# VectorE splits three late weight pieces of a hybrid retention and attention layer that GpSimd split

### Which function is being tuned?

```python
def retention_branch(q_flat, k, v, gate_flat, log_gamma, states):
    ...
    o = rms_norm(o_f + o_b)
    return o.reshape(B, L, RET_V_W).astype(gate_flat.dtype) * jax.nn.silu(gate_flat)

def merge_branches(y_ret, y_att, mg_ret, mg_att, w_o_ret, w_o_att, w_out):
    y = jax.nn.sigmoid(mg_ret) * (y_ret @ w_o_ret) + jax.nn.sigmoid(mg_att) * (y_att @ w_o_att)
    return y @ w_out

def trunk_layer(...):
    ...
    out = merge_branches(y_ret, y_att, mg_ret, mg_att, w_o_ret, w_o_att, w_out)
    x_new = x + gate[:, None] * out
```

### What does the change do?

Pieces 13, 16 and 19 leave `POOL_LO`, so GpSimd's list no longer has them and `wait_lo` counts them among VectorE's. VectorE's list gets them: 13 right behind 12, 16 between 15 and 17, with 15 moved ahead of `low_y(3)`, and 19 behind 18.

```diff
-           | {n for n in range(N_RG + 2, N_WV) if (n - N_RG) % 2} | {N_WV + n for n in (2, 5, 10, 13, 16, 19)})
+           | {n for n in range(N_RG + 2, N_WV) if (n - N_RG) % 2} | {N_WV + n for n in (2, 5, 10)})
...
             norm_y(3)
-            low_late(12)
+            low_late(12, 13)
             low_y(2)
             gate_y(3)
-            low_late(14)
+            low_late(14, 15)
             low_y(3)
-            low_late(15, 17)
+            low_late(16, 17)
...
             low_z(0)
             low_z(1)
-            low_late(18)
+            low_late(18, 19)
```

### What did one profiled run look like?

The page is one execution under the profiler, slowest core; times in us unless marked ns, Lnnn a source line. Parts: engine busy times, 40 slices in busy tenths (PEclk is TensorE's granted clock), DMA queues, the critical chain, the costliest instruction groups (busy, mean ns, idle before and its releaser), DMA issues.

```text
span 491.6 us, 5106 instructions; the slowest of 8 cores (480.3 to 491.6 us)
## 1 busy us (share of the span) xinstructions
PE 443.2 (90%) x1972; PEld 339.9 (69%) x1972; DVE 256.4 (52%) x267; ACT 278.1 (57%) x380; POOL 202.7 (41%) x110
## 2 busy tenths in 40 slices
PE   1986997989999999999677999999999999998776
PEld 0111566767888888888466888978788887786554
DVE  0245546452345334145876377548684244566982
ACT  2794775561434342238688768739835554576730
POOL 0005210042675465000825564619967683303704
PEclk9998599799999999999979899999999999999899
DMA  6999269551433421289956434666465566999811
GB/s 195 308 315 345 96 218 307 182 212 43 156 120 107 141 106 65 86 249 299 261 213 218 171 104 179 232 170 256 149 201 184 165 245 256 281 311 337 324 73 44
DMA packets 22644, 97.39 MB, mean 198 GB/s; under 512 B 2646, under 2 KB 6616, under 8 KB 13658
## 3 DMA queue, kind: packets, MB, share of 16 engines
q1 hardware_dynamic: 21600, 96.42, 58.3%
q10 hardware_dynamic: 1020, 0.64, 0.5%
HBM read 88.67 MB, written 8.39 MB: 197 GB/s over the span
## 4 chain that ended last, share of the span: by engine, by line
PE 52%; DMA 16%; ACT 9%; DVE 7%; issue 7%; POOL 6%; POOLq 1%; SPq 1%; ACTq 0%
PE ps L1342 35%; DMA w_raw<-stream_dram 10%; PE ps L1610 9%; DMA ada<-ada_dram 5%; ACT w_hi L631 4%; DVE w_lo L983 4%; PE ps L1354 3%; POOL w_lo L556 3%; PE ps L1385 3%; PE ps L1376 2%; DMA hn_raw<-h_rows 2%; ACT soft L853 1%; POOLq L141 1%; POOL hn_lo L618 1%; DVE ada_rows L1040 1%
## 5 line engine op out<-in xcount | busy, mean ns | idle before, releaser
L556 POOL TENSOR_TENSOR w_lo<-w_raw,w_hi 128x2048 fp32r<-128x2048 f32 x22 | 105.2, 4783 | 129.7 <-ACT w_hi L631 129.7
L631 ACT CAST w_hi<-w_raw 128x2048 fp32r<-128x2048 f32 x62 | 118.1, 1912 | 42.8 <-DMA w_raw<-stream_dram 42.7
L983 DVE TENSOR_TENSOR w_lo<-w_raw,w_hi 128x2048 fp32r<-128x2048 f32 x40 | 113.9, 2859 | 36.3 <-ACT w_hi L631 36.2
L1342 PE MATMUL ps<-w_hi,own_hi 128*128 128x512 f32 x120 | 50.3, 420 | 5.4 <-DVE w_lo L983 4.6
L1342 PE MATMUL ps<-w_hi,own_lo 128*128 128x512 f32 x120 | 48.5, 404 | 0.0
L1342 PE MATMUL ps<-w_lo,own_hi 128*128 128x512 f32 x120 | 48.5, 404 | 0.0
L618 POOL TENSOR_TENSOR hn_lo<-hn_raw,hn_hi 128x512 fp32r<-128x512 f32 x20 | 34.7, 1759 | 22.8 <-ACT hn_hi L912 22.8
L562 POOL TENSOR_TENSOR xh<-xh,mod_rows 128x1024 f32<-128x1024 f32 x9 | 21.5, 2386 | 48.3 <-DVE xh L1023 33.4
L1385 PE MATMUL ps<-ada,vec_cols 128*2 128x512 f32 x64 | 29.7, 625 | 12.2 <-DMA ada<-ada_dram 12.2
L1342 PEld LDWEIGHTS ps<-w_hi,own_hi 128*128 128x128 f32 x120 | 23.7, 197 | 14.1 <-DVE w_lo L983 5.9
L1610 PE MATMUL ps<-p_hi,hn_hi 128*128 128x512 f32 x80 | 31.1, 389 | 0.0
(11 more groups left out here) (217 smaller groups left out, 948.5 us busy)
## 6 DMA issues: line engine op xcount, KB each, us to landing
w_raw<-stream_dram SPq DMA_DIRECT2D x62, 1024.0 KB, 7.4
ada<-ada_dram SPq DMA_DIRECT2D x8, 1024.0 KB, 20.1
xh<-tokens_dram SPq DMA_DIRECT2D x10, 512.0 KB, 4.1
h_rows<-xh SPq DMA_DIRECT2D x10, 512.0 KB, 2.7
hn_raw<-h_rows SPq DMA_DIRECT2D x20, 256.0 KB, 3.4
kv_rows<-kvst SPq DMA_DIRECT2D x10, 256.0 KB, 2.2
k_raw<-kv_rows SPq DMA_DIRECT2D x1, 1280.0 KB, 7.8
v_raw<-kv_rows SPq DMA_DIRECT2D x1, 1280.0 KB, 12.0
```

The source lines that it names most:

```text
L556: pool.tensor_tensor(w[SLOT[n]][1][:], w_raw(n), w[SLOT[n]][0][:].bitcast(F32), ALU.subtract).then_inc(w_lo_pool, 1)
L631: act.copy(w[SLOT[n]][0][:], w_raw(n)).then_inc(w_hi, 1)
L983: dve.tensor_tensor(w[SLOT[n]][1][:], w_raw(n), w[SLOT[n]][0][:].bitcast(F32), ALU.subtract).then_inc(w_lo_dve, 1)
L1342: ins = pe.matmul(out, stat[a], mov[b], start=start and k == 0 and i == 0, stop=stop and k == len(terms) - 1 and i == 2)
```

### What were the times without the change?

| what | value |
|---|---|
| time, median of 3 runs | 495.88 us (493.78 to 495.96) |
| time of the profiled execution | 493.43 us |
| its span, slowest core (core 7) | 491.6 us |
| spans of the 8 cores | 480.3 to 491.6 us |
| TensorE busy | 443.2 us (90%) |
| VectorE busy | 256.4 us (52%) |
| ScalarE busy | 278.1 us (57%) |
| GpSimd busy | 202.7 us (41%) |

### What did the forecast say?

The prediction took the end to be set by a chain alternating between TensorE and the splits feeding it. Its terms summed to 2.5 to 3.2 us less; it took 2.7 us, giving 493.2 us, range 491.2 to 495.4.

### Faster or slower?

Run time went down by 0.62%.

| what | before | after |
|---|---|---|
| time, median of 10 runs each | 494.14 us | 491.8 us |
| ratio, 95% interval | | 0.9938 (0.9909 to 0.9966) |
| time of the profiled execution | 493.43 us | 490.2 us |
| its span, slowest core | 491.6 us | 488.0 us |
| VectorE's splits: count, busy, mean | 40, 113.9 us, 2859 ns | 43, 114.8 us, 2687 ns |

The medians hold some executions in which a whole die ran at a lower clock; the ratio leaves them out. The kernel is 0.62% faster, some 3.1 us (0.0062 times 494.14). With more runs the kernel before stands at 494.14 us, 1.7 us under the first median.

A forecast was written before the change was run, and what follows sets the result against it.

The forecast's parts named there:

- the sum: On the slowest core, the earlier output projection and the ended wait for piece 19 give 2.5 to 3.2 us less.
- VectorE's splits are slow because GpSimd splits beside them: VectorE's splits: without GpSimd beside them, 2.6 us goes on piece 14 and 3.9 us on 15 and 17.
- The rival: VectorE's splits are slowed by weight transfers, so three more cost some 4 us, 500 us in all; chance of slower 0.07.
- piece 13 delays the turn of head 3: Piece 13 on VectorE delays low_y(2) and gate_y(3) by 2.3 us, moving TensorE's turn from 457.36 to about 459.7.
- the 24 products for pieces 12 and 13: TensorE's products after its turn end near 466; the first channel half ends near 468.6, the second at 471.3 us.
- the output projection starts 2.6 us earlier: Output projection on the slowest core: starts about 2.6 us earlier than at 475.98, with merge(1) at 471.3, not 473.86.
- The forecast for core 0: Core 0, read in the same way as the slowest core, gains 2 to 2.5 us.
- VectorE has piece 19 in time: VectorE has piece 19 near 480.5, TensorE wants it at 481 or later, so 0.19 us of idle time goes.
- the end of the wait for piece 15: TensorE's idle time of 2.98 us before piece 15 goes, as pieces 14 and 15 are split by 464.3.

### Why the size came out near the forecast although a step of the sum failed

The prediction gave 493.2 us against 495.88 us, 0.54% less, with a range of 491.2 to 495.4 us. The kernel got 0.62% faster (0.34 to 0.91%), from 494.14 us to 491.8 us over ten runs each; the profiled execution took 490.2 us, which is below the range. The direction and the cause were right. That the size came so near was in part luck, as the points below show.

The main cause of the measured gain is the end of the contention between GpSimd's split of piece 16 and VectorE's splits of 15 and 17. An instruction of one of these engines that reads two tensors of 128x2048 from SBUF stands still until the other's is done: VectorE's 2.29 us became 6.43 us, of which the last 2.15 us came after the end of GpSimd's. With piece 16 alone moved to VectorE the kernel took 0.9935 (0.9908 to 0.9963) of the time before, as much as with all three moved (0.9938), and its last stretch, from VectorE's last reciprocal to the last sum, fell from 38.5 us to 34.8 us (medians of the eight cores). With two useless GpSimd subtractions set beside the changed kernel all of the gain went: 1.0039 (1.0013 to 1.0064), the stretch at 39.4 us.

Point by point:

- That VectorE's splits are slow because GpSimd splits beside them, and fall to 2.29 us: right. Pairs took 4.48 us after the change, and 7.89 and 7.29 us with GpSimd kept busy.
- The rival, that the weight transfers slow them and the time rises to 500 us: wrong. VectorE split 12 and 13 in 4.49 us while the DMA share of the stretch was 0.95 to 1.02.
- That piece 13 delays the turn of head 3 (TensorE transposes the last gated head, and the products for pieces 12 to 15 follow) by 2.3 us: right in size. The turn came 7.68 us after the last reciprocal, not 5.49 us.
- That the 24 products for pieces 12 and 13 then end near 466 us, the second channel half at 471.3 us, and that the output projection starts 2.6 us earlier: this is the step that failed. It priced all products behind the turn at the pace of the full clock, 227 ns each. On core 7 the 48 products took 12.55 us and not 10.9 us, as TensorE's granted clock was 0.77 and 0.81 for 8 us behind the idle time of 4.30 us ahead of the turn, a mean between the levels of 1.2 and 2.4 GHz. The kernel before lost as much there (0.73 and 0.84 behind 2.13 us of idle time, the products at first 427 ns apart), but TensorE then waited 2.98 us for piece 15 and so lost nothing by it. The sum took the wait away and did not put the 1.6 us that it had hidden in its place. Counted from the last reciprocal, the output projection on core 7 starts at 23.0 us, where it was 24.1 us: 1.1 us earlier and not 2.6 us, and the end comes 1.6 us earlier and not 2.5 to 3.2 us.
- The total came out in spite of it because core 7 was not typical. In the profiled execution of before its stretch was the shortest of the eight to within 0.02 us (37.2 us against a median of 38.5 us), and it ended last only since it had come last to the stretch, at 451.9 us. The median of the eight fell by 2.6 us.
- Five of the other cores (0 to 4) idled 2.9 to 3.6 us ahead of the turn of `z` (the merged output, which the output projection multiplies), as the first merge waited behind the slowed piece 17, and the clock fell behind that idle time. On cores 0 to 3 the rest, from the start of the output projection to the end, took 14.2 to 14.6 us; after the change it takes 12.6 us on every core. On core 0 the output projection starts only 0.2 us earlier than before, and 1.8 us of its gain of 2.0 us are this. The forecast for core 0, 2 to 2.5 us, held in size, but the prediction has no term for the clock.
- That VectorE has piece 19 in time, so that its move brings 0.2 us: right that it is small. Piece 19 alone moved took 1.0027 (0.9997 to 1.0056).
- Of the 3.6 us between the slowest spans of the two profiled executions (491.6 and 488.0 us), 2.0 us lie ahead of the last reciprocal (451.87 and 449.89 us), where both kernels do the same. They are not the change's.

What the prediction did not price either is that moving piece 13 takes time away. It had the delay of 2.3 us, but let the end of the wait for piece 15 outweigh it. With 13 back on GpSimd and 16 and 19 left moved the stretch is 34.1 us, and with 13 on VectorE but behind the gating of head 3 it is 33.2 us, where the change as made has 35.9 us. Piece 13 wasn't urgent: TensorE takes it after 12, and 12 only after the turn of head 3, so what stood ahead of that gating held up the piece too. The intervals of the times of these two kernels (0.9886, 0.9812 to 0.9961, and 0.9917, 0.9872 to 0.9963) overlap that of the change, so the order of the three is read from the traces, not from the times.

Open: why the clock falls on some cores and not on others after the same idle time. Behind the 2.1 us ahead of the turn of head 3 it fell on cores 1 and 7 of the kernel before, and with 13 behind the gating on cores 1, 2 and 4; behind the 4.3 us of the changed kernel it fell on all eight.

### What carries over to other kernels?

Before a two-input elementwise instruction goes to GpSimd to relieve VectorE, look at what VectorE runs in the same microseconds: on these traces the two take turns, so the relief of 2.3 us of VectorE's time cost up to 4.2 us of waiting (pieces 15 and 17 took 8.74 us on core 6 of the kernel before, and 4.48 us would do). It is free only where nothing urgent of VectorE falls into GpSimd's 4.6 us. When work moves into an engine's ordered list, put it behind the small instruction that releases TensorE, even if the work itself is wanted soon, and price what follows an idle time of TensorE at the lower clock as well as at the full one. Before a wait is counted as gained, look for what it hid: here 1.6 us of low clock ahead of it. And price such a change on all cores, from a point where they do the same, not on the core that happened to end last.

### What did the runs show of the hardware?

- VectorE and GpSimd subtractions of 128x2048 that overlap run one after the other. Measured from the end of the one in the way, VectorE's took 2.15 us (2.29 us alone) and GpSimd's 4.46 us (4.6 us alone). "GPSIMD Engine Reference" of the Trainium skill, section "3.1 Elementwise — side-by-side cycle accounting", has 2293 ns and 4497 ns for a two-input operation of that size. The trace agrees for VectorE (2.29 us) and is 1 to 3% above it for GpSimd (4.55 to 4.62 us).
- Which engine gets in first can hang on tens of nanoseconds, and differs between cores of one execution. On core 0 of the kernel before VectorE's piece 15 started at 456.55 us and GpSimd's 16 at 456.58 us; on core 7 GpSimd was first (462.62 against 463.15 us) and TensorE waited 2.98 us for piece 15. The stretch of the kernel before was 37.2 to 38.7 us on the five cores where VectorE was first and 37.2 to 39.5 us on the three where GpSimd was; where and for how long the clock fell differs among them too. With no such overlap left, the spread was 1.1 us in the changed kernel and 0.3 us with 13 behind the gating.
- The granted clock of TensorE fell in or behind idle times on some cores and not on others. Behind 4.3 us (the changed kernel) and 7.7 us (GpSimd kept busy beside it) it fell on all eight cores, behind 2.1 us (the kernel before) on two; on core 7 of the kernel before it stayed at 1.00 behind 2.98 us. Core 0 of the kernel before, with an idle time of 3.56 us that ends at 466.8 us (busy us of TensorE, its weight loads, VectorE, ScalarE and GpSimd, then granted clock, DMA share, GB/s):

```profile
461.00:465.00 4.00, 2.25 (x10) 1.52 (x9) 4.00 (x1) 0.00 (x0) 2.28 (x1) 1.00 0.31 131
465.00:469.00 4.00, 1.98 (x8) 1.43 (x8) 3.43 (x6) 1.03 (x2) 0.00 (x0) 0.69 0.00 0
469.00:473.00 4.00, 3.88 (x11) 2.88 (x10) 2.40 (x3) 3.64 (x3) 0.28 (x1) 0.50 0.00 0
473.00:477.00 4.00, 4.00 (x19) 3.29 (x18) 0.76 (x1) 0.00 (x0) 4.00 (x1) 0.96 0.01 4
```

At 0.50 eleven products fit in the 4 us, at 0.96 nineteen do.
